# Latent attention's rotary query: partner features from exchanged weight columns in place of a turning product

**Trace summary.** How to read it: one execution, slowest core, us unless ns; L and a number is a source line. 1 busy time by engine, 2 the same in 40 slices (tenths; PEclk the granted TensorE clock), 3 DMA queues, 4 the chain that set the end, 5 groups by cost and what they waited for, 6 DMA issues and landing times.

```text
span 1551.5 us, 20698 instructions
## 1 busy us (share of the span) xinstructions
PE 1425.4 (92%) x7101; PEld 1135.9 (73%) x7101; DVE 757.4 (49%) x1496; ACT 482.5 (31%) x971; POOL 557.2 (36%) x323
## 2 busy tenths in 40 slices
PE   5997899999899999999986899999889999999987
PEld 3765677677688888877774777777677888888766
DVE  3314676472556555511133667665335554555431
ACT  2222222411333333300023666664023333233210
POOL 3421233144244444554431444342453233333101
PEclk9998899999999999999997999999899999999989
DMA  5331112123133333332240110110332222221102
GB/s 142 90 73 41 55 57 65 55 86 91 56 97 92 95 94 95 93 110 86 78 110 0 55 42 27 41 41 28 107 91 53 65 56 60 60 55 54 41 1 82
DMA packets 196545, 105.40 MB, mean 68 GB/s; under 512 B 18974, under 2 KB 194428, under 8 KB 196492
## 3 DMA queue, kind: packets, MB, share of 16 engines
q1 hardware_dynamic: 195968, 103.98, 23.5%
q0 software_dynamic: 432, 0.69, 0.2%
q10 hardware_dynamic: 92, 0.02, 0.0%
HBM read 102.57 MB, written 2.10 MB: 67 GB/s over the span
## 4 chain that ended last, share of the span: by engine, by line
PE 78%; DVE 9%; issue 5%; ACT 4%; POOL 2%; DMA 1%; SPq 0%; DVEq 0%; ACTq 0%; POOLq 0%
PE ps L333 17%; PE ps L334 17%; PE ps L335 17%; PE ps L355 7%; PE ps L1121 3%; PE ps L1094 2%; PE ps L1123 2%; PE ps L415 1%; DVE att_m L1774 1%; PE ps L1103 1%; DMA w_raw<-in_w_in_dram 1%; POOL w_low L320 1%; DVE q_f L1972 1%; PE ps L906 1%; PE ps L774 1%
## 5 line engine op out<-in xcount | busy, mean ns | idle before, releaser
L320 POOL TENSOR_TENSOR w_low<-w_raw,w_high 128x1024 fp32r<-128x1024 f32 x183 | 446.6, 2441 | 807.3 <-DVE w_high L315 807.2
L333 PE MATMUL ps<-h_high,w_high 128*128 128x512 f32 x864 | 358.1, 415 | 15.5 <-DVE h_low L442 12.3
L334 PE MATMUL ps<-h_low,w_high 128*128 128x512 f32 x864 | 344.7, 399 | 0.0
L335 PE MATMUL ps<-h_high,w_low 128*128 128x512 f32 x864 | 343.0, 397 | 0.0
L315 DVE CAST w_high<-w_raw 128x1024 fp32r<-128x1024 f32 x183 | 132.5, 725 | 173.1 <-PE ps L335 77.7
L333 PEld LDWEIGHTS ps<-h_high,w_high 128*128 128x128 f32 x864 | 164.6, 190 | 60.5 <-issue 15.9
L335 PEld LDWEIGHTS ps<-h_high,w_low 128*128 128x128 f32 x864 | 164.6, 190 | 37.7
L334 PEld LDWEIGHTS ps<-h_low,w_high 128*128 128x128 f32 x864 | 164.7, 191 | 36.8 <-issue 2.2
L1863 DVE SCALAR_TENSOR_TENSOR z<-ps,cv,z 128x511 f32<-128x511 f32 x44 | 33.0, 750 | 97.8 <-ACT z L1393 97.8
L355 PE MATMUL ps<-h_high,w_high 128*128 128x264 f32 x304 | 66.6, 301 | 7.7 <-ACT nv L1641 6.9
L333 PE MATMUL ps<-m_high,w_high 128*128 128x512 f32 x176 | 72.2, 410 | 0.0
(11 more groups left out here) (302 smaller groups left out, 2502.4 us busy)
## 6 DMA issues: line engine op xcount, KB each, us to landing
w_raw<-in_w_in_dram SPq DMA_DIRECT2D x150, 256.0 KB, 3.2
w_raw<-in_w_up_dram SPq DMA_DIRECT2D x88, 256.0 KB, 3.2
w_raw<-in_w_out_dram SPq DMA_DIRECT2D x44, 256.0 KB, 3.0
w_raw<-in_w_down_dram SPq DMA_DIRECT2D x32, 256.0 KB, 3.0
w_raw<-in_w_down_dram SPq DMA_DIRECT2D x16, 192.0 KB, 2.6
rel<-in_rel_bias_dram SPq DMA_DIRECT2D x8, 384.0 KB, 3.2
x_tok<-in_x_dram SPq DMA_DIRECT2D x4, 512.0 KB, 5.5
w_raw<-in_w_oa_dram SPq DMA_DIRECT2D x8, 256.0 KB, 4.0
```

The source lines that it names most:

```text
L320: pool.tensor_tensor(w_low[:, n % RING, :], w_raw[:, n % RAW, :], w_high[:, n % RING, :].bitcast(F32), ALU.subtract).then_inc(low_made, 1)
L333: pe.matmul(acc, wh, mh, start=first and k == 0, stop=False)
L334: pe.matmul(acc, wh, ml, start=False, stop=False)
L335: done = pe.matmul(acc, wl, mh, start=False, stop=last and k == tiles - 1)
```

**Starting point.**

| what | value |
|---|---|
| median of three runs | 1553.02 us |
| the profiled execution's own time | 1553.23 us |
| its span | 1551.5 us |
| PE busy over the span | 1425.4 us (92%) |
| DVE busy over the span | 757.4 us (49%) |
| ACT, POOL busy over the span | 482.5 us, 557.2 us |
| one head of latent attention, 900 to 929 us | 29.0 us |
| in it, busy PE, DVE, ACT, POOL | 26.43, 20.18, 17.95, 12.23 us |
| granted TensorE clock in it | 1.00 |

**Computes.**

```python
def _rope(x, cos, sin):
    x1, x2 = jnp.split(x.astype(jnp.float32), 2, axis=-1)
    return jnp.concatenate([x1 * cos - x2 * sin, x2 * cos + x1 * sin], axis=-1).astype(x.dtype)
...
    q = (_rmsnorm(q_lat, q_lat_w) @ w_uq).reshape(B, L, MLA_HEADS, MLA_NOPE + MLA_ROPE)
    kv = (_rmsnorm(kv_lat, kv_lat_w) @ w_ukv).reshape(B, L, MLA_HEADS, MLA_NOPE + MLA_V)
    q_nope, q_pe = q[..., :MLA_NOPE], q[..., MLA_NOPE:]
...
    q_pe = _rope(_rmsnorm(q_pe, qpe_w), cos[None, :, None, :], sin[None, :, None, :])
...
        s = (jnp.einsum('bqhd,bkhd->bhqk', qn_b, k_nope)
             + jnp.einsum('bqhr,bkr->bhqk', qp_b, k_pe))
        p = jax.nn.softmax(s.astype(jnp.float32) * scale, axis=-1).astype(v.dtype)
        return jnp.einsum('bhqk,bkhd->bqhd', p, v)
```

**Change tried.** The second copy of the 64 rotary columns of `w_uq` is loaded with its halves exchanged, in two DMAs of 32 columns each. So the projection itself leaves on partition 64+d the partner feature of partition d. The norm weights of the upper half are exchanged too, and those of partitions 64 to 95 are negated once in the setup. `m_rotate` goes. VectorE multiplies the upper half by the sine into partitions 0 to 63 of `turned`, the lower half by the cosine in place, and adds the two twice: into the upper half and into the lower half. That is four instructions over 64 partitions where there were three over 128. The query's last projection (`m_project` 3) now waits for `p_root`, the read of bank 7 by ScalarE. One more constant is loaded, and in three later strips a DMA of three rows of tiles is split so that the count of `twice_in` stays regular.

```diff
@@ -263,13 +263,14 @@
                 kv, q = (w[0].rearrange("(k p) c -> p k c", p=P) for w in (w_ukv_2, w_uq_2))
                 return [("h", 0, 256, kv[:, :, bass.ds(i * 128 + g * 256, 256)]),
                         ("h", 512, 192, q[:, :, bass.ds(i * 96 + g * 192, 192)]),
-                        ("twice", 704, 64, q[:, :, bass.ds(i * 96 + g * 192 + 128, 64)])]
+                        ("twice", 704, 32, q[:, :, bass.ds(i * 96 + g * 192 + 160, 32)]),
+                        ("twice", 736, 32, q[:, :, bass.ds(i * 96 + g * 192 + 128, 32)])]
             if n < N_NA:
                 m = cols(w_out_2, (n - N_OM + i) * P)
                 if (n - N_OM) % 2 == 0:
                     v = w_out_2[0].rearrange("(k p) c -> p k c", p=P)
                     m = m[:1] + [(slice(0, P), (a, b), P, v[:, a:b, bass.ds((n - N_OM + i) * P, P)])
-                                 for a, b in ((4, 7), (7, 8))]
+                                 for a, b in ((4, 6), (6, 7), (7, 8))]
                 return m
             if n < N_ON:
                 m = n - N_NA
@@ -298,7 +299,7 @@
                 else:
                     rows, (a, b), width, src = load
                     dst = slot.rearrange("p (k c) -> p k c", c=width)[rows, a:b, :]
-                    if N_OM <= n < N_NA and a == 7:
+                    if N_OM <= n < N_NA and a >= 6:
                         sp.dma_start(dst, src).then_inc(s["twice_in"], 16)
                         continue
                 sp.dma_start(dst, src).then_inc(landed[n % RAW], 16)
@@ -309,7 +310,7 @@
                 return
             dve.wait_ge(landed[n % RAW], i * 16 + 32 * (n // RAW + 1))
             if N_MLA <= n < N_NA and (n - N_MLA) % 2 == 0:
-                dve.wait_ge(s["twice_in"], i * 8 + 16 * ((n - N_MLA) // 2 + 1))
+                dve.wait_ge(s["twice_in"], i * 16 + 32 * ((n - N_MLA) // 2 + 1))
             if n >= RING:
                 dve.wait_ge(strip_used, i + (n - RING + 1))
             dve.tensor_copy(w_high[:, n % RING, :], w_raw[:, n % RAW, :]).then_inc(high_made, 1)
@@ -375,7 +376,7 @@
             z_first z_mid z_done z_silu z_gated z_high z_low d_added d_placed
             lat_sq lat_sum lat_root lat_scaled lat_high lat_low pe_root_part pe_sum
             pe_part pe_turned tables_in
-            pe_split twice_in p_made p_kept01 p_sq01 p_sq2 p_kept2 p_sum p_root p_normed x_high x_low qr_turned qr_part
+            pe_split twice_in p_made p_kept01 p_sq01 p_sq2 p_kept2 p_sum p_root p_normed x_high x_low qr_part
             mv_cleared mv_kept mv_turned mv_high_ mv_low_ mg_part mg_done
             s_scored s_top s_neg s_exp s_inv s_probs s_turned s_meta s_copied_a s_copied_b s_summed s_y s_high s_low
             om_added rel_in nb_ready
@@ -384,11 +385,11 @@
             t_high t_low
             on_added out_turned out_left out_right out_stored""".split()
         s = {name: sem(name) for name in names}
-        N_CONST, N_MORE = 20, 12
+        N_CONST, N_MORE = 21, 12
 
 
         ends = {
-            "setup": [("x_ready", 8), ("gain_ready", 2), ("meta_ready", 1), ("norm_low", 16)],
+            "setup": [("x_ready", 8), ("gain_ready", 3), ("meta_ready", 1), ("norm_low", 16)],
             "qkv": [("i1_normed", 5), ("v_ready", 1), ("sv_normed", 4)],
             "att": [("a_low", 16), ("gate_kept", 16)],
             "out": [("o_added", 8)],
@@ -942,7 +943,7 @@
                         pe.wait_ge(s["p_root"], i * 12 + (6 * c - 1))
                     mm = product(pe, ps[:, 7, :], n, 512 + P, 256, 2, ql)
                 elif what == 3:
-                    pe.wait_ge(s["qr_part"], i * 6 + (3 * c + 1))
+                    pe.wait_ge(s["p_root"], i * 12 + (6 * c + 1))
                     mm = product(pe, ps[:, 7, :], n, 512, 256, 2, ql)
                 else:
                     if what == 2:
@@ -969,10 +970,6 @@
                                        start=True, stop=True)
                 mm.then_inc(s["p_sum"], 1)
 
-            def m_rotate(i, c):
-                pe.wait_ge(s["p_normed"], i * 6 + (3 * c + 1))
-                pe.matmul(ps[:, 7, :], rot[:], q_f[:], start=True, stop=True).then_inc(s["qr_turned"], 1)
-
             def m_gate(i, c, part):
                 n = N_MLA + 2 * c + 1
                 if part == 0:
@@ -1000,7 +997,6 @@
                 m_scores(i, c, 1)
                 m_sums(i, c + 1, 1)
                 m_gate(i, c + 1, 0)
-                m_rotate(i, c + 1)
                 m_turn(i, c, 1)
                 m_project(i, c + 1, 2)
                 m_scores(i, c, 2)
@@ -1051,7 +1047,6 @@
             m_sums(0, 0, 0)
             m_sums(0, 0, 1)
             m_gate(0, 0, 1)
-            m_rotate(0, 0)
             m_project(0, 0, 2)
             m_project(0, 0, 3)
             m_gate(0, 0, 2)
@@ -1260,7 +1255,11 @@
             for r, v in ((V_AQ, q_norm), (V_AK, k_norm), (V_NQ, na_q_norm_w_2), (V_NK, na_k_norm_w_2),
                          (V_QPE, mla_qpe_w_2), (V_KPE, mla_kpe_w_2)):
                 for h in range(2):
-                    const(rows_v[r:r + 1, h * 64:(h + 1) * 64], v)
+                    if r == V_QPE and h:
+                        const(rows_v[r:r + 1, 64:96], v[:, 32:64])
+                        const(rows_v[r:r + 1, 96:128], v[:, 0:32])
+                    else:
+                        const(rows_v[r:r + 1, h * 64:(h + 1) * 64], v)
             assert c == N_CONST, c
 
 
@@ -1492,7 +1491,7 @@
             def m_high_of(i, c, item):
 
                 if item == 1:
-                    act.wait_ge(s["qr_part"], i * 6 + (3 * c + 3))
+                    act.wait_ge(s["qr_part"], i * 8 + (4 * c + 4))
                 else:
                     act.wait_ge(s["p_normed"], i * 6 + (3 * c + 2 + item // 2))
                 dst, src = ((kn_high[:, c % 2, :], kn_f), (qpe_parts[:, c % 2, :], q_f[:]), (qn_high[:], q_f[:]))[item]
@@ -1695,6 +1694,8 @@
             dve.wait_ge(s["cols_ready"], 1)
             dve.tensor_scalar(aq_gain[:], col(V_AQ), HD ** -0.5, None, ALU.mult).then_inc(s["gain_ready"], 1)
             dve.tensor_scalar(nq_gain[:], col(V_NQ), HD ** -0.5, None, ALU.mult).then_inc(s["gain_ready"], 1)
+            dve.tensor_scalar(cv[64:96, C_V + V_QPE:C_V + V_QPE + 1], cv[64:96, C_V + V_QPE:C_V + V_QPE + 1], -1.0, None,
+                              ALU.mult).then_inc(s["gain_ready"], 1)
             norm_dve(dve, 0, xs, V_MIX, S, hh, hl)
             make_high(dve, 2)
             dve.wait_ge(s["meta_ready"], 1)
@@ -1972,14 +1973,17 @@
                 dve.scalar_tensor_tensor(dst, dst, gain, r, ALU.mult, ALU.mult).then_inc(s["p_normed"], 1)
 
             def m_rope(i, c, part):
-                turned = sq[:, 1, 0:S]
+                low, high, turned = slice(0, 64), slice(64, P), sq[0:64, 1, 0:S]
                 if part == 0:
-                    dve.wait_ge(s["qr_turned"], i * 2 + (c + 1))
-                    dve.tensor_tensor(turned, ps[:, 7, :], sin[:, META:L], ALU.mult).then_inc(s["qr_part"], 1)
+                    dve.wait_ge(s["p_normed"], i * 6 + (3 * c + 1))
+                    dve.wait_ge(s["p_sum"], i * 6 + (3 * c + 2))
+                    dve.tensor_tensor(turned, q_f[high, :], sin[high, META:L], ALU.mult).then_inc(s["qr_part"], 1)
                     return
-                dve.tensor_tensor(q_f[:], q_f[:], cos[:, META:L], ALU.mult).then_inc(s["qr_part"], 1)
-                dve.wait_ge(s["qr_part"], i * 6 + (3 * c + 2))
-                dve.tensor_tensor(q_f[:], q_f[:], turned, ALU.add).then_inc(s["qr_part"], 1)
+                dve.tensor_tensor(q_f[low, :], q_f[low, :], cos[low, META:L], ALU.mult).then_inc(s["qr_part"], 1)
+                dve.wait_ge(s["qr_part"], i * 8 + (4 * c + 2))
+                dve.tensor_tensor(q_f[high, :], q_f[low, :], turned, ALU.add).then_inc(s["qr_part"], 1)
+                dve.wait_ge(s["qr_part"], i * 8 + (4 * c + 3))
+                dve.tensor_tensor(q_f[low, :], q_f[low, :], turned, ALU.add).then_inc(s["qr_part"], 1)
 
             def m_gate(i, c):
                 dve.wait_ge(s["mg_part"], i * 6 + (3 * c + 3))
```

**Forecast.** The loop over four query tiles was taken to set the pace, VectorE and ScalarE sharing it with TensorE. Seven heads at 0.46 us plus 0.7 us lead-in gave 1553.0 + 3.9 = 1556.9 us, range 1550.5 to 1560.5 us.

**Outcome.** About level: a run takes 0.32% more time than it did.

The changed kernel took 1556.12 us (median of 12 runs, 1555.29 to 1564.36) beside 1553.07 us for the kernel before in the same comparison (12 runs, 1548.69 to 1554.25). The ratio is 1.0032, 95% interval 1.0019 to 1.0046: slower, by 3.0 to 7.1 us. In a later comparison it took 1558.59 us beside 1553.12 us, ratio 1.0042 (1.0027 to 1.0058).

A forecast was written before the change was run, and what follows sets the result against it.

The forecast's parts named there:

- The step that TensorE's 0.86 us per head, saved by leaving out the turning product, are given back at once: Before the third tile's scores: TensorE arrives earlier but waits for VectorE's subtraction of the meta columns, losing its 0.86 us.
- The step that the sine product on VectorE stays at about 0.68 us: On VectorE, ahead of the meta columns' subtraction and third tile's scores: the sine product keeps its time, about 0.68 us.
- The step that the added addition moves the third tile's maximum by 0.74 us: Directly before that maximum on VectorE: about 0.69 us of addition plus some 0.05 us of wait delay it by 0.74 us.
- The step that 0.46 of these 0.74 us reach the rest of the head, by way of VectorE's copy of the next query: After the third tile's scaling: the copy starts at 935.84 instead of 935.38, passing on 0.46 us in seven heads, 3.2 us.
- The step that the lead-in of the first head takes the whole 0.7 us: In the first head's lead-in, where the query's chain runs bare: the added addition costs its whole 0.7 us.
- The step that the smaller DMAs and the constant are hidden: In the weight loads and setup: the smaller DMAs and the added constant were taken to be hidden.
- The sum: Over the whole kernel: 3.2 us from seven heads and 0.7 us from the first head's lead-in, 3.9 us slower.

**Why the prediction was right, and which step of it was off.**

**The main cause.** The change is slower because it puts one more addition of 0.69 us on VectorE directly ahead of the third query tile's maximum, in a loop that VectorE, ScalarE, GpSimd and TensorE run round together, while the turning product that it takes off TensorE was worth nothing there. The kernel before with only that addition put in took 1.0033 times as long (1.0020 to 1.0047), with a head of 29.72 us as in the changed kernel (29.69 us; 29.04 us before). The kernel before with only the product taken out took 1.0007 times as long (0.9990 to 1.0025), with a head of 29.06 us.

**The forecast against the outcome.** Forecast was 1556.9 us, 0.25% over the kernel before, with a chance of 0.50 for a time within 0.3% and of 0.35 for one slower by more. Measured was 1556.12 us, ratio 1.0032 (1.0019 to 1.0046). The direction and the rough size hold; on which side of 0.3% it lies, this interval leaves open. That the median came within 0.8 us of the forecast is in part luck, since the steps that the forecast sums up come to 5.3 us in the profiles and not to 3.9 us.

**The step that TensorE's 0.86 us per head, saved by leaving out the turning product, are given back at once.** Held. With the product alone left out the head stayed at 29.06 us, and TensorE waited 0.5 us for VectorE's scaling at the next turning of the probabilities and the rest at the next scores.

**The step that the sine product on VectorE stays at about 0.68 us.** Held: 0.69 us over 64 partitions with both inputs in SBUF, against 0.68 us over 128 partitions from PSUM. Half the partitions save no time. It did start 0.12 us later, which the forecast did not have.

**The step that the added addition moves the third tile's maximum by 0.74 us.** Nearly: 0.70 us (from 7.12 to 7.82 us between the second and the third tile's maximum).

**The step that 0.46 of these 0.74 us reach the rest of the head, by way of VectorE's copy of the next query.** This step was off, in its size and in its path: the head grew by 0.65 us, seven heads by 4.5 us in place of 3.2. The copy itself moved by only 0.31 us (from 10.10 to 10.41 us behind the second tile's maximum), and the fourth tile's maximum with it by 0.30 us (from 13.30 to 13.60 us). What the forecast did not follow is the other branch: the third tile's scaling, its turned copies, the rounding of a weight strip (`w_high`), GpSimd's low part of that strip (`w_low`), and then the norm scaling of the next query on VectorE, which ended 0.53 to 0.56 us behind `w_low` in every profile, however early it started. In the timelines that branch carried 0.65 us into the fourth tile; no run takes it apart.

**The step that the lead-in of the first head takes the whole 0.7 us.** Held, at 0.72 us between GpSimd's low part of the key and that of the rotary query. In the first profile of the changed kernel it stands beside some 2.2 us from a lower granted clock (0.78 in place of 0.98 between 840 and 864 us). That loss needs no addition: the kernel with only the loads of the change had a late lead-in too, 44.86 us between two strips' roundings where the kernel before had 43.49 us, and the same total as the kernel before. Whether the addition makes it more frequent, ten profiles do not settle.

**The step that the smaller DMAs and the constant are hidden.** Held: with the loads and the setup alone the ratio was 1.0002 (0.9989 to 1.0016).

**The sum.** 7 x 0.65 + 0.72 = 5.3 us, against 3.9 us forecast and 3.0 to 7.1 us by the interval. The difference of the first medians, 3.05 us, is at the low end; in the second comparison the medians differ by 5.5 us.

**What stays open.** One kernel does not fit. With the upper half's addition left out and all else changed, the head was 29.16 us, yet the median was 1555.74 us beside 1551.61 us (1.0033, 1.0021 to 1.0044), as much as with the addition. With the lower half's addition left out instead, the head was the same and the ratio 1.0008 (0.9994 to 1.0022). Its loads alone (1.0002) and its rotation alone (0.9988) cost nothing. A lower clock does not explain it: its seven executions had mean clocks of 0.964 to 0.968 and took 1554.07 to 1557.38 us, while the 15 executions of the kernel before beside them with the same mean clocks took 1550.07 to 1554.53 us, 3.8 us less by the medians. So the heads show the added addition as the cost, and of the two runs that take one addition out again the total confirms it in one. A smaller thing is found but not explained: every kernel with the rotation over 64 partitions and one addition had a head 0.12 to 0.15 us longer than 29.04 us, as much as the sine product starts later there (3.87 us behind the second tile's maximum in place of 3.76 us), and with it the third tile's scores. In the changed kernel this is covered by the additions behind it. Why that product starts later, no run shows.

**What to carry to other kernels.**

In this loop, which several engines run round, taking work off the busiest one (TensorE, 26.4 of 29 us) moved nothing, as it was not the one waited for at that place; before trading its time for another's, look which engine's instruction ends last ahead of each of its waits. An instruction put directly ahead of a link of such a loop cost its whole length there (0.70 us), and how much of it reaches the end is found by following every branch behind it, the one through GpSimd and the weight preparation too. A pause of VectorE is not free for being long enough: the one of 1.09 us tried here was taken up by GpSimd's subtraction, and an addition of 0.69 us put into it cost 0.7 us a head, and up to 2.2 us where TensorE's longer wait was followed by a lower clock.

**What the runs showed of the hardware.**

- **VectorE behind GpSimd.** An addition of 64x512 with two SBUF inputs took 0.69 us alone and 1.74 us when GpSimd's subtraction (1.28 us) had started 0.09 us earlier; it ended 0.55 us after GpSimd. A scaling of 128x512 took 0.75 us with nothing on GpSimd beside it, and 0.85, 1.73 and 2.08 us beside GpSimd's `w_low`, behind whose end it ended by 0.54 to 0.55 us in all three cases.
- **The clock can multiply a small delay.** In the kernel before with an addition put into VectorE's pause, 0.7 us added ahead of the next head's scores cost 1.2 us more one step later, as TensorE fell from 2.4 to 1.2 GHz for part of the next 10 us (granted clock 0.83). The Trainium skill, "TensorE: Matmul & The Clock Gate", Part 1, tells of these two levels and that idleness brings the lower one; the trace agrees, since the fall came behind the longest wait of the head, 2.06 us, where the kernel before waited 1.34 us and stayed at 1.00. It does not follow every time: in one head of the same profile a wait of 1.96 us left the clock at 1.00, and the head took 29.74 us in place of some 31.2 us.
- **Half the partitions, the same time.** 64x512 and 128x512 additions both took 0.69 us.
- **The time of an execution goes largely with its mean clock.** The same changed kernel had spans of 1554.3 us (mean clock 0.966) and 1550.8 us (0.974) with equal heads. But executions of the kernel before with mean clocks of 0.964 to 0.968 still lay between 1550.07 and 1554.53 us. An effect of 5 us in 1553 is read from the steps inside the stage and from many runs, not from two spans.
